# A decoder layer on 8 cores: fewer of VectorE's modulation products in the first three chunks of FFN1 and more in the rest, and ScalarE's high parts of the weights made two chunks ahead, behind the silu

### What does this kernel compute?

```python
def modulate(h, shift, scale):
    return h * (1.0 + scale) + shift

def swiglu(h, w_in, w_out):
    a, b = jnp.split(h @ w_in, 2, axis=-1)
    return (jax.nn.silu(a) * b) @ w_out

# decoder_layer; all in float32, D_MODEL 1024, D_FF 2816, prompt of 512 tokens, 8 samples of 4
mod = jax.nn.silu(c) @ w_ada + b_ada
sh1, sc1, g1, sh2, sc2, g2, sh3, sc3, g3 = jnp.split(mod[:, None, :], N_MOD, axis=-1)
h = modulate(rmsnorm(x, norm_ffn1), sh1, sc1)
x = x + 0.5 * g1 * swiglu(h, ffn1_w_in, ffn1_w_out)
h = modulate(rmsnorm(x, norm_mix), sh2, sc2)
...                      # token mixing: an S5 group and a retention group, one output projection
h = modulate(rmsnorm(x, norm_ffn2), sh3, sc3)
x = x + 0.5 * g3 * swiglu(h, ffn2_w_in, ffn2_w_out)
...                      # final norm, modulated with two more rows of the same kind
```

### Which lines change?

`room` gives the first three up chunks of the first half weights of 2, 3 and 4 in place of 8 each, and the sum of `room` falls from 220 to 205. The products fall on the chunks so (worked out from `ada_share`; total 144 in both):

| | up, chunks 0 to 10 | down, chunks 0 to 7 |
|---|---|---|
| first half, before | 5 5 5 5 6 5 5 5 6 5 0 (52) | 4 4 4 4 4 3 4 4 (31) |
| first half, after | 1 2 3 5 6 6 5 6 6 5 0 (45) | 4 5 4 4 4 4 5 4 (34) |
| second half, before | 6 5 5 5 5 6 5 5 5 6 0 (53) | 4 4 0 0 0 0 0 0 (8) |
| second half, after | 5 6 6 5 6 6 5 6 5 6 0 (56) | 4 5 0 0 0 0 0 0 (9) |

In ScalarE's program the high part of an up chunk moves from ahead of the silu of the chunk before to behind the silu of the chunk two before, and ahead of the high part of that chunk's hidden tile.

```diff
 def ada_share(j, i):
 
     up = [DT if f < HT - 1 else 0 for f in range(HT)]
-    room = up + [DT - 2] * DT + up + [DT - 2 if m <= ADA_LAST else 0 for m in range(DT)]
+    room = [2, 3, 4] + up[3:] + [DT - 2] * DT + up + [DT - 2 if m <= ADA_LAST else 0 for m in range(DT)]
     n = (HT + DT) * j + i
...
             for j in range(2):
                 for f in range(HT):
                     i, n = HT * j + f, UNITS * j + 2 * f
-                    if j or f >= 2:
-                        split_hi(UP[j] + f + 1)
+                    if j and f == 0:
+                        split_hi(UP[j] + 1)
                     act.wait_ge(acc_ready, n + 1)
                     if i >= 2:
                         act.wait_ge(freed_dve, (HT + DT) * j + f - 1 if f >= 2 else HT * j)
                     fn(tmp[i % 2][:], bank(n), ACT.Silu).then_inc(freed_act, 1)
+                    if i and f < HT - 1:
+                        split_hi(UP[j] + f + 2)
                     act.wait_ge(freed_dve, (HT + DT) * j + f + 1)
                     copy(hid[:, f, 0], h32[i % 2][:]).then_inc(hid_hi_ready, 1)
```

### What did one profiled run look like?

One profiled execution on the slowest core, in us unless ns is written; L12 is line 12 of the kernel. 1 busy time (PEld: TensorE's weight loads), 2 busy tenths in 40 slices (PEclk: granted clock), 3 DMA queues, 4 the chain that ended last, 5 costly groups with the idle time before them and its releaser, 6 DMA issues.

```text
span 663.6 us, 9858 instructions; the slowest of 8 cores (651.3 to 663.6 us)
## 1 busy us (share of the span) xinstructions
PE 627.2 (95%) x3943; PEld 467.7 (70%) x3943; DVE 482.3 (73%) x776; ACT 206.8 (31%) x285; POOL 206.4 (31%) x278
## 2 busy tenths in 40 slices
PE   4799899999999999999999899999989989999995
PEld 1457687888888778887888688887777976323554
DVE  0656999999699899999998657557798735003493
ACT  5414234313211122231312444574040401003372
POOL 0000003999999999996000000160000000000000
PEclk9999899999999999999999999999989979999987
DMA  8997455669555756563746123312494894999920
GB/s 252 337 346 261 152 196 185 222 222 284 202 205 217 275 203 250 190 259 126 275 160 222 70 87 108 127 33 96 133 310 161 276 360 163 316 324 343 360 115 20
DMA packets 21821, 140.11 MB, mean 211 GB/s; under 512 B 2448, under 2 KB 3728, under 8 KB 7440
## 3 DMA queue, kind: packets, MB, share of 16 engines
q1 hardware_dynamic: 21776, 139.49, 60.3%
HBM read 138.58 MB, written 0.90 MB: 210 GB/s over the span
## 4 chain that ended last, share of the span: by engine, by line
PE 44%; DVE 28%; DMA 12%; issue 11%; ACT 4%; SPq 1%; DVEq 0%; POOLq 0%; POOL 0%; ACTq 0%
DVE pn L846 15%; PE acc L1613 8%; PE acc L1819 7%; PE acc L1421 6%; DVE wlo L1032 6%; DMA ada_pe<-in_ada_pe 4%; PE acc L1426 4%; PE acc L1674 3%; DMA raw<-in_down 3%; PE acc L1850 3%; DMA more<-in_down 2%; PE acc L1558 2%; ACT whi L562 2%; DVE h L1070 1%; DVE hid L1074 1%
## 5 line engine op out<-in xcount | busy, mean ns | idle before, releaser
L846 DVE SCALAR_TENSOR_TENSOR pn<-ada,c_row 128x1024 f32<-128x1024 f32 x144 | 182.9, 1270 | 6.1 <-ACT c_row L648 2.6
L1421 PE MATMUL acc<-hl,whi 128*128 128x512 f32 x640 | 157.9, 399 | 2.9 <-ACT whi L562 2.9
L1421 PEld LDWEIGHTS acc<-hl,whi 128*128 128x128 f32 x640 | 121.4, 190 | 33.3 <-ACT whi L562 3.7
L1032 DVE TENSOR_TENSOR wlo<-raw,whi 128x2048 fp32r<-128x2048 f32 (+2 forms) x40 | 81.3, 2033 | 10.2 <-ACT whi L562 9.5
L562 ACT ACTIVATE whi<-raw 128x2048 fp32r<-128x2048 f32 (+2 forms) x43 | 71.6, 1667 | 54.2 <-DMA raw<-in_down 43.9
L1426 PE MATMUL acc<-hl,wlo 128*128 128x512 f32 x304 | 77.6, 397 | 0.3 <-DVE wlo L1032 0.2
L1421 PE MATMUL acc<-hid,whi 128*128 128x512 f32 x308 | 74.5, 397 | 0.4 <-ACT whi L562 0.4
L1421 PEld LDWEIGHTS acc<-hid,whi 128*128 128x128 f32 x308 | 57.9, 188 | 15.0 <-ACT whi L562 0.9
L1426 PEld LDWEIGHTS acc<-hl,wlo 128*128 128x128 f32 x304 | 57.1, 188 | 14.9 <-DVE wlo L1032 1.1
L562 ACT ACTIVATE hid<-h 128x512 fp32r<-128x512 f32 x22 | 13.9, 632 | 165.9 <-DVE h L1070 165.9
L543 POOL TENSOR_TENSOR hl<-h,hl 128x256 fp32r<-128x256 f32 (+1 forms) x16 | 12.6, 787 | 124.0 <-ACT hl L562 123.8
(11 more groups left out here) (356 smaller groups left out, 942.7 us busy)
## 6 DMA issues: line engine op xcount, KB each, us to landing
ada<-in_ada SPq DMA_DIRECT2D x36, 1024.0 KB, 5.9
raw<-in_up SPq DMA_DIRECT2D x26, 1024.0 KB, 8.6
raw<-in_down SPq DMA_DIRECT2D x16, 704.0 KB, 6.5
ada_pe<-in_ada_pe SPq DMA_DIRECT2D x8, 1024.0 KB, 27.7
raw<-in_proj SPq DMA_DIRECT2D x8, 1024.0 KB, 4.9
late<-in_up SPq DMA_DIRECT2D x7, 1024.0 KB, 12.8
raw<-in_down SPq DMA_DIRECT2D x4, 1024.0 KB, 12.7
late<-in_down SPq DMA_DIRECT2D x4, 1024.0 KB, 17.5
```

Source lines behind the costliest of these rows:

```text
L846: ins = stt(out=junk, in0=ada[i % 2][:, k], scalar=1.0, in1=c_row[:, c], op0=ALU.mult, op1=ALU.mult, accum_out=mod[:, ADA_DVE[2 * i + k], ...
L1032: tt(low(c)[:, at:n], buffer(c)[:, at:n], high(c)[:, at:n].bitcast(F32), ALU.subtract).then_inc(lo_ready, 1)
L1421: mm(bank(n), w_of(whi[c % HI], t), rhs[:, t, part], start=(t == 0 and part == 0), stop=False)
```

### How fast was the old version?

| | before |
|---|---|
| time, median of 3 runs | 667.08 us |
| lowest to highest | 665.06 to 668.6 us |
| profiled execution, its own time | 665.38 us |
| its span, slowest core (core 7) | 663.6 us |
| spans of the 8 cores | 651.3 to 663.6 us |
| granted TensorE clock of the cores | 0.979 to 0.994 |
| TensorE busy | 627.2 us, 95% |
| VectorE busy | 482.3 us, 73% |
| ScalarE busy | 206.8 us, 31% |
| GpSimd busy | 206.4 us, 31% |

### Faster or slower?

New time over old: 1.0039, so close to no change.

The change took the kernel from 665.62 us to 669.14 us (medians of 20 runs each); the ratio is 1.0039, with a 95% interval of 1.0024 to 1.0054: a small but clear loss, less than half a per cent. Executions in which TensorE's clock stayed low for a long stretch (5 of 20 with the change, 2 of 20 before) count in the two medians but not in this ratio, so that the loss to be explained is the ratio's 0.39%, 2.6 us, and not the 3.5 us between the medians.

A forecast was written before the change was run, and what follows sets the result against it. The prediction took TensorE to bound the kernel in FFN1, with VectorE close beside it. It summed -4.0 and +4.3 to +5.6 us to about no change, 667.5 us, 8 times in 10 between 662.5 and 671.5 us.

The forecast's parts named there:

- early gain: TensorE's hole at chunk 3, 2.63 us of wait and 1.4 us of slow matmuls, closes: 4.0 us, perhaps 0.3 more at chunk 6.
- Closed twice over: Chunk 3's hole closes by nine products fewer in chunks 0 to 2 and by a high part not awaiting the hidden tile.
- The loss by put-off products: Extra VectorE products delay low parts without slack: 1.8 us of wait at the 234 us chunk, another 2.5 us by 311.26 us.
- a single gap of size on VectorE, of 2.02 us: VectorE's gap at 222 us, where a load came late; extra products can fill it, leaving 1.8 of 3.8 us as wait.
- the first of the two points: The low part of the chunk at 234 us, where TensorE already waits 0.18 us; three more products fall ahead of it.
- The wait for `lam_p`, 1.3 us more: In the last down chunks, an extra product ahead of TensorE's 2.1 us wait for `lam_p` may add 1.3 us.
- The forecast sum of +0.3 to +1.6 us: Whole kernel: gain of 4.0 us against loss of 4.3 us, up to 5.6; about no change, 667.5 us.
- That ScalarE, waiting for the end of a chunk, would hold VectorE up in each chunk: Slower tail: ScalarE waits before the hidden tile's high part, giving 672 us; chance 0.25 for slower by over 0.5%.
- That VectorE would absorb the work: Faster side: VectorE absorbs the extra products, only the early gain stays, 663 us; chance 0.25 for faster by over 0.5%.

### Why was the prediction right, and what it missed?

**The main cause.** The early gain is real and is lost again at two later waits on VectorE. Nine products fewer in the first three chunks close TensorE's hole at chunk 3, and TensorE is 5.0 us ahead by 304 us. But VectorE has hardly a gap from 170 us on, and there it now has 99 products instead of 92, five of the seven more ahead of the low part that follows the `eigenvalues` steps (steps of the token mixing that VectorE computes in between). VectorE takes 83.5 us, in place of 79.7, for the stretch up to that low part from the one near 230 us (82.4 us with the new split of the products alone, 79.8 us with the new order alone). TensorE waits 4.04 us for that low part, runs at a lowered clock behind that for another 2.3 us, and waits 1.3 us more for `lam_p`, an operand for the token mixing that VectorE makes behind its last products. The sum at the end of FFN1 is +3.2 us on the slowest cores and +2.8 us in the mean of the eight; the ratio of the times, 1.0039, is 2.6 us. With the new split of the products alone both waits were there (1.95 to 3.66 us on all cores, and 3.4 us for `lam_p` on the two at full clock); with ScalarE's new order alone the wait for `lam_p` stood at 2.1 us and six of eight cores had none near 308 us, and the kernel took 660.9 us where the kernel before took 662.5 us (ratio 0.999, interval 0.997 to 1.001).

**The early gain of 4.0 us, perhaps 0.3 more: right, a little small.** The wait of 2.63 us and the slow matmuls behind it went; chunk 3's second unit started 4.1 us earlier, and 5.0 us had been won by 304 us (4.6 us in the mean of the cores).

**"Closed twice over": wrong for the order.** ScalarE's new order alone only turns the 2.6 us for the high part into 1.9 us for the low part of the same chunk, because VectorE is still behind, and on five cores 1.7 us of slow matmuls follow. The smaller share alone closes the hole.

**The loss by put-off products, 1.8 us at 234 us and 2.5 us at 311 us: right in sum, wrong in place, and in part by luck.** The 4.3 us came as one wait of 4.04 us near 308 us on the slowest core and most others. Only one core came near the split that was forecast: 1.00 us for a low part at 231 us, behind 1.50 us for a high part, and 2.44 us near 311 us. The forecast counted a single gap of size on VectorE, of 2.02 us. The core that it was read from has another, of 3.21 us, ahead of the low part made at 173.47 us. On the slowest core after the change that low part was made 6.5 us earlier, at 166.96 us, behind a gap of 1.36 us, while TensorE was 4.6 us earlier, so that VectorE came to the first of the two points with slack. And ahead of the 4.04 us lie 1.24 us that are not products at all, but VectorE's own wait for a load of `ada`, the weights of the products, which the forecast does not have; four cores without such a wait came to 4.1 to 4.4 us. How much of the wait would go without that load was not tested.

**The wait for `lam_p`, 1.3 us more: right.** The forecast had it as a possible addition to the sum. It went from 2.06 to 3.40 us. With one product moved away from ahead of it, it fell back to 2.2 to 2.4 us.

**The term that was mis-sized: the clock behind the new waits.** The sum had 1.4 us of slow matmuls in the early gain, but none in the loss, although the new waits are longer than the old one. Behind the 4.04 us wait the slow matmuls cost 2.3 us, and around the wait for `lam_p` 0.8 us more than before; in the mean of the eight cores it was 1.6 and 0.4 us. The forecast sum of +0.3 to +1.6 us came out at +3.2 us at the end of FFN1 and at +2.6 us in the ratio of the times for this reason, although the early gain was 1.0 us larger than forecast. The range of 662.5 to 671.5 us held the time of 669.14 us. That it lay only 1.6 us above the forecast of 667.5 us is luck in part: the forecast started from 667.08 us, the median of 3 runs, and the kernel before took 665.62 us over 20.

**The rivals.** That ScalarE, waiting for the end of a chunk, would hold VectorE up in each chunk didn't come about: VectorE waited for the hidden tile's high part 2.1 us in all after the change and 1.4 us before. That VectorE would absorb the work, so that only the early gain stays, didn't either: TensorE's waits of 4.04 and 3.40 us are the work that it couldn't absorb. With six products made in its gap at the last up chunk of the first half, the hidden tile of that chunk came late instead, by 0.8 to 3.7 us, the larger part of it behind a late load of `ada`.

### What carries over to other kernels?

An engine that is nearly always busy and feeds the one that bounds the kernel is a queue with a lag: work taken from its head and put behind shows up as a wait at the next place without slack, not as an average. Before side work is shifted, look for the low part (here at 311.26 us, used at 313.61) that arrives just in time, and count the work ahead of it. A wait of TensorE of a few microseconds should be priced with the slow matmuls that may follow it, in the losses as in the gains: here 1.4 to 2.5 us behind waits of 3.8 to 4.4 us, but nothing behind one of 2.44 us, nor behind one of 3.65 us on one core that had only the new split. An idle stretch of the feeding engine is free only if nothing waits for what it makes at its end, and if the loads that the moved work needs have landed by then.

### What did the runs show of the hardware?

Beside the short drops, TensorE has a long one here: a granted clock of 0.81 of 2.4 GHz, between the two levels of 1.2 and 2.4 GHz, for about 170 us. Eight transposes take 1.22 us in it instead of 1.03, 22 matmuls of 128x512 take 5.95 us instead of 5.32, and a core's span is some 15 us longer. In the profiled executions it always struck cores in pairs (0 and 1, 2 and 3, 4 and 5, 6 and 7), and it began at a wait of TensorE: near 308 us (8 cores of three runs, all with waits of 2.9 to 4.4 us there) or near 375 us (16 cores of four runs, with waits for `lam_p` of 3.4 to 6.0 us). In these executions it never began at 375 us in the kernels where that wait was 2.1 to 2.4 us, and at 308 us never in those without such a wait. On two chips other than that of the result 25 of the 26 executions of the five kernels with a wait of over 3 us took 676 us or more, but only 3 of the 34 of the kernel before and of ScalarE's new order alone. The wait doesn't decide alone: on the chip of the result 15 of 20 executions of the change were without it, in its profiled execution all eight cores had a wait of over 3 us and none had the long low clock, and in one run a wait of 3.7 us at 167 us did not bring it. What sets it off is not shown.

The Trainium skill, in "TensorE: Matmul & The Clock Gate", section "Part 1: The HAM clock gate", tells of a peak-current limiter that takes a die to 13/16 of the clock once three of its cores run dense matmuls, and holds it while the load lasts. The level, 0.81, agrees with these traces. The rest differs, and the measurements decide: pairs of cores, not dies, had it; with TensorE busy throughout 240 to 300 us on all eight cores the granted clock was 1.00 on each; and it was back at 1.00 by 500 to 560 us, while all eight cores were still busy with matmuls.
